# Row broadcasts from one 36-row operand, and the first chunk's convolution and gates placed between the weight splits

## The edit

1. The high and the low part of a row lie in one tensor, the high part in partitions 0 to 3, the low part in 32 to 35, and the selector has ones for both. One product a head replaces two. Partitions 4 to 31 are set to zero once.
2. One half of a two-part tensor, `gate2` and `o_th1`, becomes staging buffer 0 in place of the convolution's accumulator. VectorE then runs the four taps of chunk 0 between groups of splits.
3. The gates of chunk 0 (transposes, a small product, bias adds, logarithms) move ahead of the projection `p_gg(0)` on TensorE, of the last group of splits on VectorE, and of the squares and high parts of chunk 1 on ScalarE.

```diff
-        o_th = [sb(f"o_th{p}", [P, M_WIDTH]) for p in range(2)]
+        gate2_o = sb("gate2_o", [P, 2, W])
+        gate2 = gate2_o[:, 0, :]
+        o_th = [sb("o_th0", [P, M_WIDTH])[:, :], gate2_o[:, 1, :]]
...
-            part = {"fg": "c_hi", "l": "c_lo", "ig": "winter_hi", "ig2": "winter_lo"}.get(n)
+            part = {"fg": "c", "ig": "winter"}.get(n)
             if part:
-                split[part] = nc.alloc_sbuf_tensor_at(part, [M_HEADS, P], F32R, offset=row_start)
+                split[part] = nc.alloc_sbuf_tensor_at(part + "_split", [LOW + M_HEADS, P], F32R, offset=row_start)
...
-        sel = sb("sel", [M_HEADS, M_HEADS, P], F32R)
+        sel = sb("sel", [LOW + M_HEADS, M_HEADS, P], F32R)
...
-        stage = [acc[:, :, :].rearrange("p a b -> p (a b)"), cth[:, :, :].rearrange("p a b -> p (a b)"),
+        stage = [gate2_o[:, :, :].rearrange("p a b -> p (a b)"), cth[:, :, :].rearrange("p a b -> p (a b)"),
...
+            for row in ("c", "winter"):
+                link(pool.tensor_copy(split[row][0:LOW, :], ident[0:LOW, LOW:LOW + 1].to_broadcast([LOW, P])))
+            both = LOW + M_HEADS
+            for h in range(M_HEADS):
+                one = pool.tensor_tensor(sel[:, h, :], ident[0:both, h:h + 1].to_broadcast([both, P]),
+                                         ident[0:both, LOW + h:LOW + h + 1].to_broadcast([both, P]), ALU.add)
...
             split_hi(G_GG)
             out_vg(0, 0)
+            logs(0)
             x_high(1, 1)
             x_square(1)
             x_high(1, 0)
             out_gg(0, 0)
-            logs(0)
...
-            p_gg(0, x_T_between=True)
             pe.wait_ge(small_loaded, 48)
             pe.wait_ge(consts_v, 1)
             pe.wait_ge(masks, 1)
             gates(0, 0)
             decays(0)
+            p_gg(0, x_T_between=True)
...
-                        for i, half in enumerate(("_hi", "_lo")):
-                            nc.tensor.matmul(bank[b][:, h * P:(h + 1) * P], sel[:, h, :], split[row + half][:, :],
-                                             start=(i == 0), stop=(i == 1))
+                        nc.tensor.matmul(bank[b][:, h * P:(h + 1) * P], sel[:, h, :], split[row][:, :], start=True, stop=True)
...
-            for g in (0, G_Q, G_O, G_QKG):
+            for g in (0, G_Q, G_O):
                 split_lo(g)
+            convolve(0, 0, range(1))
+            split_lo(G_QKG)
+            convolve(0, 0, range(1, 2))
...
             split_lo(G_V_)
...
+            convolve(0, 0, range(2, 3))
             split_lo(G_VG)
-            split_lo(G_GG)
+            convolve(0, 0, range(3, 4))
             out_misc(0, 0)
             v.wait_ge(masks, 1)
             v.wait_ge(small_loaded, 48)
+            gates(0)
+            split_lo(G_GG)
             x_low(1, 1)
             x_low(1, 0)
             out_gate(0)
             v.wait_ge(zeros_stored, 32)
-            gates(0)
-            convolve(0, 0, range(CONV_K // 2))
 
             def mix(c, par):
                 last, nxt = is_last(c), 1 - par
-                convolve(c, par, range(CONV_K // 2, CONV_K))
+                if not isinstance(c, int) or c > 0:
+                    convolve(c, par, range(CONV_K // 2, CONV_K))
```

More of the change, by code:

```diff
@@ L61 @@
 ENTRIES, RING_W = 28, 4
+LOW = 32
 PER_SLOT = ENTRIES // RING_W
@@ L187, in mixer_phase @@
         vg = sb("vg", [P, G_WIDTH])
-        gate2 = sb("gate2", [P, G_WIDTH])
         misc = sb("misc", [P, MISC])
@@ L430, in _ @@
             link(pool.tensor_copy(lmask[:, len(LEVELS), :], ident[:, :]))
[L431 to L434, removed]
+            for row in ("c", "winter"):
[4 more added lines that the diff above has]
+                                         ident[0:both, LOW + h:LOW + h + 1].to_broadcast([both, P]), ALU.add)
+                if h < M_HEADS - 1:
+                    link(one)
+            one.then_inc(masks, 1)
             x_power(1, 1)
@@ L538, in out_o @@
                 act.wait_ge(o_ready, m + 1)
-                nc.scalar.activation(o_th[par][:, :], bank[1][:, :], ACT.Tanh, scale=xhrs[par][:, :]).then_inc(o_out, 1)
+                nc.scalar.activation(o_th[par], bank[1][:, :], ACT.Tanh, scale=xhrs[par][:, :]).then_inc(o_out, 1)
             def out_v(m, par):
@@ L551, in out_gg @@
                 act.wait_ge(gg_ready, m + 1)
-                nc.scalar.activation(gate2[:, :], bank[0][:, :], ACT.Tanh, scale=xhrs[par][:, :]).then_inc(gg_tanh, 1)
+                nc.scalar.activation(gate2, bank[0][:, :], ACT.Tanh, scale=xhrs[par][:, :]).then_inc(gg_tanh, 1)
             def out_misc(m, par):
@@ L612, in mix @@
                 link(nc.scalar.activation(rows["winter"][:, :], rows["c"][:, :], ACT.Exp, bias=m_row[nxt][:, P - 1:P]))
-                link(nc.scalar.activation(split["winter_hi"][:, :], rows["winter"][:, :], ACT.Copy))
-                link(nc.scalar.activation(split["c_hi"][:, :], rows["c"][:, :], ACT.Copy))
+                link(nc.scalar.activation(split["winter"][0:M_HEADS, :], rows["winter"][:, :], ACT.Copy))
+                link(nc.scalar.activation(split["c"][0:M_HEADS, :], rows["c"][:, :], ACT.Copy))
                 link(nc.scalar.activation(rows["floor"][:, :], m_row[par][:, :], ACT.Exp, scale=-1.0))
@@ L1020, in out_gate @@
                 v.wait_ge(gg_tanh, m + 1)
-                nc.vector.scalar_tensor_tensor(gate2[:, :], gate2[:, :], 1.0, bank[0][:, :],
+                nc.vector.scalar_tensor_tensor(gate2, gate2, 1.0, bank[0][:, :],
                                                ALU.add, ALU.mult).then_inc(gate_done, 1)
@@ L1113, in mix @@
                 v.wait_ge(rows_exp, c + 1)
-                step(nc.vector.tensor_tensor(split["c_lo"][:, :], rows["c"][:, :], split["c_hi"][:, :].bitcast(F32),
+                step(nc.vector.tensor_tensor(split["c"][LOW:, :], rows["c"][:, :], split["c"][0:M_HEADS, :].bitcast(F32),
                                              ALU.subtract))
-                nc.vector.tensor_tensor(split["winter_lo"][:, :], rows["winter"][:, :],
-                                        split["winter_hi"][:, :].bitcast(F32), ALU.subtract).then_inc(split_ready, 1)
+                nc.vector.tensor_tensor(split["winter"][LOW:, :], rows["winter"][:, :],
+                                        split["winter"][0:M_HEADS, :].bitcast(F32), ALU.subtract).then_inc(split_ready, 1)
                 v.wait_ge(conv_tanh, c + 1)
@@ L1240, in mix @@
                 link(nc.vector.tensor_tensor(ym, ym, rs8[:, 0:M_HEADS].unsqueeze(2).to_broadcast([P, 4, P]), ALU.mult))
-                step(nc.vector.scalar_tensor_tensor(y[:, 0:M_WIDTH], o_th[par][:, :], 1.0, y[:, 0:M_WIDTH],
+                step(nc.vector.scalar_tensor_tensor(y[:, 0:M_WIDTH], o_th[par], 1.0, y[:, 0:M_WIDTH],
                                                     ALU.add, ALU.mult))
                 v.wait_ge(og_used, c + 1)
-                nc.vector.scalar_tensor_tensor(y[:, M_WIDTH:], y[:, M_WIDTH:], xrs[par][:, :], gate2[:, :],
+                nc.vector.scalar_tensor_tensor(y[:, M_WIDTH:], y[:, M_WIDTH:], xrs[par][:, :], gate2,
                                                ALU.mult, ALU.mult).then_inc(y_ready, 1)
```

## What the kernel has to compute

```python
h = concat([meta, x])
h = h + hybrid_mixer(rmsnorm(h, norm1_g), w_in, conv_w, conv_b, gate_b, ...)   # the change is in here
h = h + hierarchical_moe(rmsnorm(h, norm2_g), ...)       # top-1 group of 4, top-2 of its 8 experts
return rmsnorm(h, final_norm_g)[:, N_META:]

def hybrid_mixer(xn, w_in, ...):
    qk_m, v_m, o_m, ig, fg, q_g, k_g, v_g, gate_g, code_g = split(xn @ w_in)
    qk_m = silu(causal_depthwise_conv(qk_m, conv_w, conv_b))          # 4 taps
    h_m = mlstm_heads(q_m, k_m * d ** -0.5, v_m, ig + b0, log_sigmoid(fg + b1))
    y_m = head_rmsnorm(h_m) * sigmoid(o_m)
    la = log_sigmoid(code_g @ a_w2 + a_b) / G_TAU
    y_g = head_rmsnorm(gla_heads(q_g * dk ** -0.5, k_g, v_g, la)) * silu(gate_g)
    return concat([y_m, y_g]) @ w_out

# in mlstm_heads, per chunk and head (4 heads)
b = cumsum(lf);  m_inter = b + m_state
dmat = where(causal, b[:, None] - b[None, :] + ig[None, :], -inf)
m_t = maximum(m_inter, max(dmat))
s = (q @ k.T) * exp(dmat - m_t[:, None]);  w_inter = exp(m_inter - m_t)
```

## Baseline

| what | value |
|---|---|
| measured, median of 3 | 2064.0 us (2063.85 to 2065.24) |
| profiled execution's own time; its span | 2063.69 us; 2061.9 us |
| TensorE, VectorE, ScalarE, GpSimd busy | 91%, 45%, 30%, 13% of the span |
| TensorE busy in 172 to 1050 us (middle chunks) | 852.04 of 878 us, at 0.97 of full clock |
| TensorE busy in 93 to 110 us (start of chunk 0's mixing) | 16.34 of 17 us |
| VectorE, chunk 0: last four splits | begin at 80.98, 82.35, 83.72, 85.10 us |
| VectorE, chunk 0: gates (after the transposes) | from 91.16 to about 92.97 us |
| VectorE, chunk 0: convolution, four taps | from 92.90 to about 101.8 us |
| start of the last product of the projection ahead of the last four pieces | 81.75 us |

### Its profile

One profiled execution on the slowest core, in us unless ns is written; L12 is line 12 of the kernel. 1 busy time (PEld: TensorE's weight loads), 2 busy tenths in 40 slices (PEclk: granted clock), 3 DMA queues, 4 the chain that ended last, 5 costly groups with the idle time before them and its releaser, 6 DMA issues. The chain is left out here.

```text
span 2061.9 us, 29343 instructions
## 1 busy us (share of the span) xinstructions
PE 1878.1 (91%) x9722; PEld 1499.8 (73%) x9723; DVE 934.7 (45%) x2511; ACT 624.8 (30%) x1112; POOL 274.8 (13%) x410
## 2 busy tenths in 40 slices
PE   5799999999999999999997799994899999999990
PEld 3577777877778777787776588874777777777760
DVE  4655655556655566555665533336122222222123
ACT  5543443334433344333443522220011111111113
POOL 3000000000000000000000400011122222222225
PEclk9899999999999999999998799995899999999995
DMA  8977776677766677667776144337499887887738
GB/s 316 368 243 253 252 266 235 220 244 255 264 231 218 246 261 258 227 218 253 264 246 227 63 171 162 147 128 277 158 364 304 301 288 221 267 254 234 215 90 336
DMA packets 131049, 492.15 MB, mean 239 GB/s; under 512 B 17898, under 2 KB 20020, under 8 KB 118724
## 3 DMA queue, kind: packets, MB, share of 16 engines
q1 hardware_dynamic: 111860, 421.95, 57.5%
q0 software_dynamic: 14400, 52.44, 10.5%
q10 hardware_dynamic: 4752, 17.30, 2.2%
HBM read 416.14 MB, written 75.50 MB: 238 GB/s over the span
## 5 line engine op out<-in xcount | busy, mean ns | idle before, releaser
L718 PE MATMUL bank<-w_in_hi,x_hi 128*128 128x512 f32 x952 | 409.6, 430 | 36.4 <-DVE w_ring L1007 18.3
L722 PE MATMUL bank<-w_in_hi,x_lo 128*128 128x512 f32 x952 | 387.3, 407 | 0.0
L719 PE MATMUL bank<-w_ring,x_hi 128*128 128x512 f32 x952 | 387.2, 407 | 0.0
L1767 PE MATMUL bank<-region 128*128 x1536 | 342.5, 381 | 5.5 <-DVE region L1907 5.5
L1767 PEld LDWEIGHTS bank<-region 128*128 128x128 f32 x1536 | 293.8, 191 | 66.2 <-issue 28.1
L718 PEld LDWEIGHTS bank<-w_in_hi,x_hi 128*128 128x128 f32 x952 | 184.8, 194 | 107.2 <-DMA w_ring<-w_split_dram 39.1
L722 PEld LDWEIGHTS bank<-w_in_hi,x_lo 128*128 128x128 f32 x952 | 185.7, 195 | 45.3
L719 PEld LDWEIGHTS bank<-w_ring,x_hi 128*128 128x128 f32 x952 | 185.9, 195 | 34.6
L1791 PE MATMUL bank<-region,hidT 128*128 x376 | 173.7, 605 | 0.0
L1915 DVE TENSOR_TENSOR hid<-silu_gate,bank 128x256 f32<-128x256 f32 x48 | 20.2, 421 | 312.9 <-ACT silu_gate L1695 312.9
L439 POOL TENSOR_TENSOR rs<-ms,mhalf 128x8 f32<-128x8 f32 x17 | 28.0, 1647 | 788.9 <-DVE ms L1219 788.9
(11 more groups left out here) (303 smaller groups left out, 2787.1 us busy)
## 6 DMA issues: line engine op xcount, KB each, us to landing
w_ring<-w_split_dram SPq DMA_DIRECT2D x448, 512.0 KB, 4.5
region<-w_gate SPq DMA_DIRECT2D x32, 1024.0 KB, 5.0
region<-w_up SPq DMA_DIRECT2D x32, 1024.0 KB, 7.3
region<-w_down SPq DMA_DIRECT2D x32, 1024.0 KB, 11.9
w_split_dram<-w_ring SPq DMA_DIRECT2D x28, 512.0 KB, 8.0
yT_dram<-conv_tanh ACTq DMA_DIRECT2D x17, 512.0 KB, 5.5
x_in<-x ACTq DMA_DIRECT2D x16, 512.0 KB, 6.7
yT<-yT_dram SPq DMA_DIRECT2D x16, 512.0 KB, 4.3
```

Of the source, the lines that this page charges most:

```text
L718: nc.tensor.matmul(dst, xhi[:, k, :], hi_w(g, pos, i), start=first, stop=False)
L719: mm = nc.tensor.matmul(dst, xhi[:, k, :], lo_w(g, pos, i), start=False, stop=False)
L722: mm = nc.tensor.matmul(dst, xlo[:, k, :], hi_w(g, pos, i), start=False, stop=last)
L1767: mm = nc.tensor.matmul(bank[2 + p][:, i * D_EXPERT:(i + 1) * D_EXPERT], xT[p][:, k, :], w, start=(k == 0), stop=(k == KT - 1))
```

## Expected

The prediction took TensorE to bound the mixer: 2064.0 us, less 14.7 for fewer broadcast products, plus 1.7 for reload waits and 3.5 for the prologue, gave 2054.5 us, range 2050 to 2060.

## Timing with the edit

The changed kernel takes 2037.66 us (median of 4 runs, 2034.3 to 2038.21), against 2063.93 us for the kernel before in the runs beside it (2056.47 to 2065.24).

What follows compares the result with a forecast made beforehand.

Steps and rivals of the forecast that it cites:

- TensorE bounds the middle chunks, so work taken off it shortens them: Middle chunks of the mixer: TensorE sets the pace and VectorE, idle 2.40 us until broadcasts and transposes end, can follow.
- Eight products fewer are worth 0.92 us a chunk: Broadcast products of a chunk: 8 instead of 16 at 0.115 us each save 0.92 us, 14.7 us over sixteen chunks.
- A 36-row operand costs nothing over a 4-row one: Broadcast products: the taller operand should add no time, as 128-row products take the same 0.27 us.
- Part comes back as waits for the ring, 1.7 us: TensorE's waits for weight-ring reloads: reloads get 0.92 us less a chunk to catch up, so 1.7 us of gain return.
- The way to the other side that was named, the ring giving back all: Projections: the ring sets their pace, nearly all 14.7 us return as reload waits, total 2067 us; slower had chance 0.04.
- The prologue loses 3.5 us through the late last split: Prologue: chunk 0's gates delay the last four splits on VectorE, moving first reload and chunk 1's first projection 3.5 us.
- The convolution taken out of VectorE's path buys nothing: Chunk 0: doing the convolution early gains nothing, as TensorE hardly waits for VectorE there.

## Review

### Why the prediction was right in direction and wrong in size

The main cause of the measured 26 us is twofold, and its larger half was not in the prediction: 16 small broadcast products in one stretch took TensorE's clock to half for the projection pieces behind them in 14 of the first 16 chunks, and 8 never did. With the same 16 products issued as eight and eight, a projection piece between, the kernel before went from 2065.2 to 2049.2 us: 16.0 us with no product less. The split itself costs 0.34 us a chunk, so the clock's part is larger, some 21 us by this estimate. From that kernel to the 36-row broadcasts with the old prologue, 2034.8 us, it is another 14.4 us, which hold the eight products fewer a chunk and that price of the split.

A middle chunk went from 64.61 to 62.50 us, 2.11 less. Of these, 0.80 us are the products' own time, so 1.31 are left for the clock. Two other traces give the same size: the kernel with the split was 1.00 us a chunk faster, which with the 0.34 us of the split makes 1.34; and where the 36-row products were issued twice, the chunks with a fall of the clock took 1.6 us longer than those without.

- *TensorE bounds the middle chunks, so work taken off it shortens them.* Right. The chunk went from 64.61 to 62.50 us, and VectorE's wait for the broadcasts only shrank, from 2.40 us to 1.52 in a middle chunk (the one with the broadcasts at 492.64 us before and 483.96 after).
- *Eight products fewer are worth 0.92 us a chunk.* Nearly right as the products' own time: from the first product to the transposes it went from 1.84 to 1.04 us, 0.80 us. Wrong as the worth of the change, and this is the step that failed: the prediction priced the products by their own duration and took the clock as given. The profile before had the sign of it: granted clock 0.97 over the middle chunks with TensorE hardly idle, an average that doesn't say where in the chunk it was lost. In stretches of a microsecond the trace shows it: 0.50 from 495.6 to 498.6 us, right behind the broadcasts.
- *A 36-row operand costs nothing over a 4-row one.* Nearly right. The 36-row products took 0.285 and 0.271 us on the mean for the two rows, the same eight products with 4 rows 0.283 and 0.270, and cutting the operand to 4 rows left the time at 2037.0 us. But the transposes behind them began 0.09 us later with 36 rows, which is most of what 0.80 lacks to 0.92. The Trainium skill, "TensorE: Matmul & The Clock Gate", section "LDWEIGHTS (loading the stationary operand)", says that a weight load's time goes by its columns and not by its contraction rows. The trace agrees: loads of 4 rows by 128 columns took 0.185 and 0.187 us on the mean, loads of 36 rows 0.186 and 0.188.
- *Part comes back as waits for the ring, 1.7 us.* Right in direction and too large. Over the same 14 chunks TensorE's waits for reloads of the weight ring were 14.5 us before and 15.0 after. The way to the other side that was named, the ring giving back all, did not come about.
- *The prologue loses 3.5 us through the late last split.* The delays are there: the last split began 2.86 us later, the first reload 2.70, and the first projection of chunk 1 2.65, as the gates' chain on VectorE took 1.74 us from 82.25 to 83.99. That they cost the whole kernel time is not shown. Against the same broadcasts with the old order the lag was 1.23 us at chunk 1 and none at chunk 15 (1047.93 against 1048.35 us), and the medians differ by 2.9 us with overlapping ranges.
- *The convolution taken out of VectorE's path buys nothing.* Right: in chunk 0 VectorE then waited 4.98 us for ScalarE, and the broadcasts of that chunk began at 112.67 us instead of 110.13.

So the forecast time missed by 17 us mainly because of one term it did not have. The errors of the other terms are small beside it: 0.12 us a chunk on the products, 1.2 us on the ring, and up to 3.5 us on the prologue.

The runs of the kernel before scatter from 2056 to 2067 us. Of the 13 beside the experiments the three fastest (2058.2 to 2060.9 us) had a mean granted clock of 0.949 to 0.950, the other ten 0.944 to 0.949. That fits fewer falls of the clock in the fast ones; where in them it fell is not known.

### What to carry to other kernels

When a loop that keeps TensorE busy shows a mean granted clock below 1.00, cut it into stretches of a microsecond and find the place; what stands just ahead of the fall may cost more than its own time. Here a run of 16 small products, split by six large ones without any work added, gave 16 us by that alone, though the split took 0.34 us a chunk. Compare waits over the same chunks and not over the same microseconds, or a faster kernel seems to wait more than it does. In a prologue, look first for the chain that the next phase waits for (here the last store of a split, then its reload) before work is put ahead of it.

### What the runs showed that was not expected

TensorE's clock fell while the engine had no idle time in the trace. The two levels are plain in it: 1.00 (2.4 GHz) up to the end of the broadcasts and 0.50 (1.2 GHz) from 495.6 us on, back before 499.6. The Trainium skill, "TensorE: Matmul & The Clock Gate", section "What's actually happening", names these two states of the clock gate and says that a hardware monitor sets them by how busy the array has been recently. The trace agrees on the states.

What decided on the fall here was how many small products stood in one stretch, not their height: 16 products of 4 rows had it in 14 of 16 chunks, 16 of 36 rows in 11, and 8 of either height, or 16 cut in two, in none. Three things stay open. Why the same 16 products brought no fall in two and in five of the chunks is not known. Nothing between 8 and 16 was measured. And the number of products was not told apart from the length of the stretch (1.84 and 1.93 us against 0.95 and 1.04). That all these products count as busy in the profile (2.00 of 2.00 us in the stretch) is what made it easy to miss.
